# Weight casts, their stores, constants and state transfers re-queued, and attention begun four blocks later, in a hybrid decoder step on eight cores

**Profiler page.** One profiled execution on the slowest core, in us unless ns is written; L12 is line 12 of the kernel. 1 busy time (PEld: TensorE's weight loads), 2 busy tenths in 40 slices (PEclk: granted clock), 3 DMA queues, 4 the chain that ended last, 5 costly groups with the idle time before them and its releaser, 6 DMA issues.

```text
span 1772.3 us, 26576 instructions; the slowest of 8 cores (1753.4 to 1772.3 us)
## 1 busy us (share of the span) xinstructions
PE 1514.7 (85%) x8696; PEld 752.4 (42%) x8859; DVE 802.7 (45%) x1350; ACT 758.6 (43%) x1428; POOL 62.4 (4%) x110
## 2 busy tenths in 40 slices
PE   0187654999999987787999999999999999998897
PEld 0044322444444453333445554444444444444343
DVE  0134522554545544555644444545545554445223
ACT  0256523544544454322355444644454435443322
POOL 2000000000000000222000000000000000000000
PEclk9997887999999998988999999999999999999899
DMA  8703396996544446434552435543553455435231
GB/s 183 207 1 67 85 203 192 217 262 224 196 161 166 156 139 182 167 125 161 181 182 103 159 126 179 202 155 133 189 190 143 155 190 185 152 143 192 100 143 48
DMA packets 52916, 281.06 MB, mean 159 GB/s; under 512 B 10256, under 2 KB 11280, under 8 KB 26896
## 3 DMA queue, kind: packets, MB, share of 16 engines
q1 hardware_dynamic: 42544, 245.26, 38.2%
q0 software_dynamic: 10240, 34.08, 11.3%
HBM read 258.35 MB, written 48.63 MB: 173 GB/s over the span
## 4 chain that ended last, share of the span: by engine, by line
PE 56%; issue 13%; DMA 11%; DVE 9%; ACT 9%; POOL 1%; SPq 1%; DVEq 0%; ACTq 0%; another core or an unknown queue 0%; POOLq 0%
PE pb L1028 28%; PE pb L1063 22%; DMA s_wr<-wall 6%; ACT s_xnb L1211 4%; DVE s_XR L1494 4%; DMA s_XR<-x 3%; DMA ss<-region 2%; DVE s_bt L1417 2%; PE pb L1114 1%; PE pb L1037 1%; ACT s_tv L1213 1%; PE pb L1020 1%; DVE s_xnb L1396 1%; ACT s_Enb L1275 1%; ACT s_rs L1215 1%
## 5 line engine op out<-in xcount | busy, mean ns | idle before, releaser
L1028 PE MATMUL pb<-s_hnT,s_wr 128*128 128x512 bf16 x1980 | 482.4, 387 | 12.5 <-DVE s_kTz L1470 3.0
L1063 PE MATMUL pb<-s_wr,s_aT 128*128 128x512 bf16 x2009 | 482.6, 383 | 2.8 <-DVE s_aT L1488 0.6
L1250 ACT ACTIVATE s_aT<-pb 128x512 bf16<-128x512 f32 x256 | 152.2, 596 | 376.0 <-PE pb L1028 375.6
L1028 PEld LDWEIGHTS pb<-s_hnT,s_wr 128*128 128x128 bf16 x2048 | 198.2, 99 | 235.2 <-issue 25.7
L1063 PEld LDWEIGHTS pb<-s_wr,s_aT 128*128 128x128 bf16 x2048 | 198.7, 99 | 230.5 <-issue 12.9
L1494 DVE TENSOR_TENSOR s_XR<-pb,s_XR 128x512 f32<-128x512 f32 x320 | 216.1, 687 | 164.3 <-PE pb L1063 161.6
L1028 PE MATMUL pb<-s_xnT,s_wr 128*128 128x512 bf16 x1059 | 243.9, 383 | 4.8 <-DVE s_xnT L1409 1.8
L1211 ACT ACTIVATE s_xnb<-s_XR 128x1024 bf16<-128x1024 f32 x96 | 101.2, 1054 | 244.2 <-DVE s_XR L1494 190.7
L1028 PEld LDWEIGHTS pb<-s_xnT,s_wr 128*128 128x128 bf16 x1088 | 105.5, 99 | 129.3 <-issue 9.4
L1488 DVE TENSOR_TENSOR s_aT<-s_aT 128x512 bf16<-128x512 bf16 x128 | 54.8, 428 | 204.6 <-ACT s_aT L1250 204.1
L1020 PE MATMUL pb<-s_ident,s_xnb 128*128 128x128 bf16 x528 | 45.0, 235 | 111.4 <-DVE s_xnb L1396 111.4
(11 more groups left out here) (198 smaller groups left out, 1287.2 us busy)
## 6 DMA issues: line engine op xcount, KB each, us to landing
s_wr<-wbf SPq DMA_DIRECT2D x156, 1024.0 KB, 5.4
s_XR<-x SPq DMA_DIRECT2D x60, 512.0 KB, 7.9
s_wr<-wall POOLq DMA_DIRECT2D x23, 1024.0 KB, 16.6
wbf<-s_wr SPq DMA_DIRECT2D x23, 1024.0 KB, 15.1
y<-s_XR SPq DMA_DIRECT2D x32, 512.0 KB, 3.8
region<-st POOLq DMA_DIRECT2D x16, 256.0 KB, 4.0
ss<-region POOLq DMA_DIRECT2D x16, 256.0 KB, 2.8
s_wr<-wbf SPq DMA_DIRECT2D x6, 512.0 KB, 5.3
```

What stands on the lines that cost most here:

```text
L1028: i = e.matmul(pb, lhsT=W[:, k, st.col0:st.col0 + 128], rhs=M.xT[st.src][:, k, :], start=(k == 0), stop=(k == 7))
L1063: i = e.matmul(pb[:, 0:cols], lhsT=rows, rhs=W[:, k, 0:cols], start=(k == 0), stop=(k == 7))
L1250: e.activation(out=a, in_=M.pb[st.bk[0]], func=AF.Relu).then_inc(act.sems[taken(st.bk)[0]], 1)
```

**Old kernel.**

| what | value |
|---|---|
| median of 3 runs (lowest to highest) | 1774.11 us (1773.93 to 1774.67) |
| the profiled execution's own time / its span on the slowest core | 1773.33 us / 1772.3 us |
| spans of the eight cores | 1753.4 to 1772.3 us |
| mean granted TensorE clock, by core | 0.960 to 0.964 of full speed |
| TensorE matmul busy | 1514.7 us, 85% of the span |
| VectorE / ScalarE / GpSimd busy | 802.7 / 758.6 / 62.4 us |
| hardware queue / software queue | 245.26 MB, 38.2% / 34.08 MB, 11.3% of the 16 DMA engines |
| casts of chunks, GpSimd's queue | 23 of 1024 KB written, median 16.6 us to landing |
| stores of chunks, SyncE's queue | 23 of 1024 KB, median 15.1 us to landing |

**Computes.**

```python
def _layer(h, ln_mix, w_in, lb, hg_norm, sinks, w_out, ln_mlp, w_up, w_down, S0, ck=None, cv=None):
    xn = _rmsnorm(h, ln_mix)
    zq, zf, zi, zg, sq, sk, sv = _split(xn @ w_in)
    o_hg, S_new = _hgrn2(zq, zf, zi, zg, lb, hg_norm, S0)      # gated recurrence, 4 heads, state 128 x 128
    ...
    o_swa = _swa_prompt(q, k, v, sinks)                        # window of 128 keys; sample: _swa_sample with a cache
    h = h + jnp.concatenate([o_hg, o_swa], axis=-1) @ w_out
    u = _rmsnorm(h, ln_mlp) @ w_up                             # 1024 -> 4096
    h = h + jnp.square(jax.nn.relu(u)) @ w_down                # 4096 -> 1024
    return h, S_new, k_buf, v_buf
# one layer over the prompt (4096 tokens a core) and over the sample tokens (16 x 8 a core); a final _rmsnorm; inputs are float32
```

**Change tried.** The small constants are issued ahead of the first weight casts. Stores of cast chunks move to GpSimd's queue, each one or two casts later. Six chunks (14, 18, 22, 15, 19, 23) are cast from DRAM straight to the bf16 copy in DRAM: three behind the sixth cast, and one behind each of the next three. The x tiles of group 1 wait for the third cast. The state loads and stores of the sample tile move to SyncE's queue. The interleaved stages begin with four feed-forward blocks ahead of attention, before with none. The norms behind the output projection are placed at steps 1, 3, 5 of what follows, and the last eight feed-forward blocks of group 6 are kept for the norms of group 7.

```diff
+LEAD = 4
+AHEAD = (14, 18, 22, 15, 19, 23)
...
+def paced(P):
+
+    return P.raw[-2:-1] if P.raw else [P.x_of[i][0] for i in range(G)]
+
+
+def store_one(P):
+    cid, s, ready = P.to_store.pop(0)
+    P.add("w_store", cid=cid, slot=s, ready=ready)
+
+
+def w_ahead(P):
+
+    if not P.ahead:
+        return
+    cid = P.ahead.pop(0)
+    P.add("w_ahead", cid=cid, after=paced(P))
+    P.stored[cid] = P.tick("w_ahead%d" % cid, 16)
+    P.raw.append(P.stored[cid])
...
 def w_load(P, load):
...
     if cid in P.stored:
         P.ready_of[load] = P.tick("w_in%d" % s, 16)
+        while P.to_store:
+            store_one(P)
         P.add("w_load", cid=cid, slot=s, after=[P.stored[cid]] + after)
         P.slot_out[s] = []
     else:
         P.ready_of[load] = P.tick("w_cast%d" % s, 16)
-        held = P.raw[-2:-1] if P.raw else [P.x_of[i][0] for i in range(G)]
-        P.add("w_raw", cid=cid, slot=s, after=after + held, ready=P.ready_of[load])
+        P.add("w_raw", cid=cid, slot=s, after=after + paced(P))
         P.raw.append(P.ready_of[load])
-        P.add("w_store", cid=cid, slot=s, ready=P.ready_of[load])
+        if len(P.to_store) > 1:
+            store_one(P)
+        P.to_store.append((cid, s, P.ready_of[load]))
         P.stored[cid] = P.tick("w_store%d" % s, 16)
         P.slot_out[s] = [P.stored[cid]]
+        if len(P.raw) == 6:
+            w_ahead(P)
+            while P.to_store:
+                store_one(P)
+            w_ahead(P)
+            w_ahead(P)
+        elif len(P.raw) > 6:
+            w_ahead(P)
     P.slot_of[load] = s
...
     for _ in range(lead):
-        step("b", genB)
-    b0 = done["b"]
+        step("a", genA)
+    a0 = done["a"]
     while ok["a"] or ok["b"]:
-        fa = done["a"] / max(1e-6, total["a"])
-        fb = (done["b"] - b0) / max(1e-6, total["b"] - b0)
+        fa = (done["a"] - a0) / max(1e-6, total["a"] - a0)
+        fb = done["b"] / max(1e-6, total["b"])
...
     for q in range(16):
+        if q:
+            P.add("s_store", q=q - 1)
         R, Q = P.bank(), P.bank()
...
         load_x(P, n, n)
+    P.add("late_consts")
     w_prefetch(P)
-    P.add("late_consts")
...
     for n in range(G, 2 * G):
+        P.x_free[n] = P.raw[2:3]
         load_x(P, n, n)
...
-    for _ in spread(P, gen, pend, (0, 2, 4, 6)):
+    for _ in spread(P, gen, pend, (1, 3, 5)):
...
-            interleave(P, "a%d" % g, genA, genB)
+            rest = None
+            if g + 2 == NG:
+                rest = genA
+                genA = some(genA, 56)
+            interleave(P, "a%d" % g, genA, genB, LEAD)
...
-                for f, j, p in pend:
-                    f(j, p)
+                for _ in spread(P, rest, pend, (1, 3, 5)):
+                    pass
...
 def pool_program(pool, P, M, T):
...
+        elif st.kind == "w_store":
+            pool.wait_ge(*st.ready)
+            n = 2048 if st.cid == 5 else 4096
+            e.dma_start(out=T.wbf[st.cid][:, 0:n], in_=M.wring[st.slot][:, 0:n]).then_inc(pool.sems["w_store%d" % st.slot], 16)
+        elif st.kind == "w_ahead":
+            for h in st.after:
+                pool.wait_ge(*h)
+            e.dma_start(out=T.wbf[st.cid], in_=T.wall[st.cid]).then_inc(pool.sems["w_ahead%d" % st.cid], 16)
...
             q = st.q
-            for a in st.loads:
-                for h in st.free:
-                    pool.wait_ge(*h)
-                if a >= 3:
-                    pool.wait_ge("ss_out%d" % (a % 3), 16 * (a // 3))
-                e.dma_start(out=M.S0[a % 3], in_=T.st[a].rearrange("h d v -> d h v")).then_inc(pool.sems["s0_in%d" % (a % 3)], 16)
             for a in st.casts:
...
-            pool.wait_ge("s_sn", q + 1)
-            e.dma_start(out=T.ss[q].rearrange("h d v -> d h v"), in_=M.S0[q % 3]).then_inc(pool.sems["ss_out%d" % (q % 3)], 16)
...
 def sp_program(sp, P, M, T):
...
-        elif st.kind == "w_store":
-            sp.wait_ge(*st.ready)
-            n = 2048 if st.cid == 5 else 4096
-            e.dma_start(out=T.wbf[st.cid][:, 0:n], in_=M.wring[st.slot][:, 0:n]).then_inc(sp.sems["w_store%d" % st.slot], 16)
...
+        elif st.kind == "s_state":
+            for a in st.loads:
+                for h in st.free:
+                    sp.wait_ge(*h)
+                if a >= 3:
+                    sp.wait_ge("ss_out%d" % (a % 3), 16 * (a // 3))
+                e.dma_start(out=M.S0[a % 3], in_=T.st[a].rearrange("h d v -> d h v")).then_inc(sp.sems["s0_in%d" % (a % 3)], 16)
+        elif st.kind == "s_store":
+            q = st.q
+            sp.wait_ge("s_sn", q + 1)
+            e.dma_start(out=T.ss[q].rearrange("h d v -> d h v"), in_=M.S0[q % 3]).then_inc(sp.sems["ss_out%d" % (q % 3)], 16)
```

More of the change, by code:

```diff
@@ L23 @@
 NAT = 16
+LEAD = 4
 EPS = 1e-6
 RBYTES = 20608
-IN_CHUNKS = (2, 0, 1, 3, 4, 5)
+AHEAD = (14, 18, 22, 15, 19, 23)
 class St:
@@ L80, in __init__ @@
         self.raw = []
+        self.to_store = []
+        self.ahead = list(AHEAD)
         self.next = 0
@@ L700, in sample_items @@
         yield 1.0
+    P.add("s_store", q=15)
     M = P.bank()
@@ L793, in make_plan @@
                 nxt = B
-                for _ in spread(P, in_steps(P, nxt, g + 2, xr, S.x_ready if g + 2 == GS else None, S), pend, (0, 2, 4, 6, 8)):
+                for _ in spread(P, in_steps(P, nxt, g + 2, xr, S.x_ready if g + 2 == GS else None, S), pend, (1, 3, 5)):
                     pass
@@ L855 @@
             + ["y_out%d" % i for i in range(NX + 1)] + ["w_in%d" % i for i in range(NSLOT)] + ["w_cast%d" % i for i in range(NSLOT)]
-            + ["w_store%d" % i for i in range(NSLOT)] + ["s0_in%d" % i for i in range(3)] + ["ss_out%d" % i for i in range(3)])
+            + ["w_store%d" % i for i in range(NSLOT)] + ["w_ahead%d" % i for i in AHEAD] + ["s0_in%d" % i for i in range(3)] + ["ss_out%d" % i for i in range(3)])
 WORK_SEMS = (["filled%d" % i for i in range(8)] + ["taken%d" % i for i in range(8)]
```

**Forecast.** TensorE was taken to bound the span once weights are in, but loads and two queues' issue order the first 300 us; 45 + 25 + 15 + 10 = 95 us saved takes 1774 to 1679 us, range 1640 to 1712.

**Effect.** Change in run time: -5.6%.

The changed kernel takes 1675.06 us (median) against 1774.39 us for the kernel before in the same comparison: a ratio of 0.9441, 95% interval 0.94 to 0.9482. The profiled execution spans 1674.9 us on its slowest core. Executions in which all cores of one die ran at a lower clock, some per cent longer, are left out of every time and ratio given here.

A forecast was written before the change was run, and what follows sets the result against it.

The forecast's parts named there:

- The start: Before the first projection: constants issued first let the projection follow the casts, ending near 78 instead of 129 us; 45 us saved.
- The first feed-forward stage: First feed-forward stage: stores leave the x tile's queue, ending TensorE's 37.8 us wait; less for casts, 25 us saved.
- The sample stage: Sample tile's stage: moving state loads and stores off GpSimd's queue frees about half of TensorE's 32.3 us wait; 15 us.
- Late attention and the regrouped tail: Late start of attention and the regrouped tail: counted together at 10 us saved, an allowance without a row.
- The way named for a slower result: Six DRAM-to-DRAM casts, 18 us each without overlap, delay awaited chunks by 110 us; about 1790 us; slower: chance 0.03.

**Why the prediction was right in the sum and wrong in a term.**

The main cause of the measured gain is shown: in the kernel before, small constants stood on an in-order queue behind six stores that waited for weight casts. Moving only the constants to the front took the kernel before from 1778.7 to 1722.5 us (ratio 0.9682), 56 of about 99 us. The first norms do not read these constants. In ScalarE's program two short steps on them stand ahead of the norms, so a second in-order program passed the wait on. The chain of waits of the kernel before:

```profile
73.83 1.28 ACT L1222
75.33 1.05 ACT s_xnb L1211 x2
```

L1222 computes from the constant that lands last, at 72 us, and the norms (L1211) run right behind it, although the first four x tiles had landed by 12.5 us.

The start, predicted at 45 us because the projection would follow the casts and end near 78 us: right, mechanism and size. The projection did end at about 78 us, the first output projection came 49.3 us earlier, and nothing of it was given back: the later casts are released by the slots of that projection and moved with it (with the constants alone moved, the first of them behind the first output projection is issued 14.6 us after its start, against 14.7 us before). In the changed kernel the constants' place alone should not matter, since the stores have left their queue; by the program's order either move is enough for the constants, but no run took the constants back alone.

The first feed-forward stage (from the first to the second output projection), predicted at 25 us because an x tile, behind which TensorE waited 37.8 us, would no longer land behind a chunk store: this step failed. The stage gained 10.6 us, and the tile's early arrival is not what shortened it. Without the six casts from DRAM to DRAM it took 197.2 us, as much as before (195.0 us), with the tile free: six waits for weight casts, 28.5 us together, stood in place of the one for the tile, and 27 us instead of 7 us of the stage's work ran at the lower level of TensorE's clock. With the chunk stores put back on the queue that loads x, and the six casts kept, TensorE waited 13.7 us for the tile and no longer for casts, and the stage stayed at 181.0 us against 184.4 us; that run is no clean test, since its stage began 24.4 us later. Behind the wait for the tile lay a second one of nearly the same price: the back-to-back casts, which now stand in the chain in its place. The forecast took a third off the tile's wait for the casts, where all of it had to go. What shortened the stage, by 12.8 us, is that six of the casts are done ahead of use, while the slots are held and the DMA has room (from 80 to 160 us its share is 0.33 and 0.39 without them, 0.98 and 0.97 with them).

What the moved stores do buy, which the forecast did not name: with the stores back on the x queue and the six casts running, the x tiles of group 1 are issued behind the stores and land after 36.6 us; with the constants alone moved, and no such casts beside them, they land after 9.0 us. That makes the first output projection 24.4 us later. So the move guards the first gain from the casts made ahead; over moving the constants alone it is no gain of its own (first output projection at 151.2 us in the changed kernel, at 148.2 us with the constants alone moved).

The sample stage (from the third to the fourth output projection), predicted at 15 us as half of the 32.3 us that TensorE waited for GpSimd's state casts: right mechanism, and the wait is indeed halved (16.0 us left), but the step gained 22.3 us. TensorE's idle time in it fell from 49.8 to 34.0 us, as forecast; its work, the same matmuls, also took 209.5 us instead of 218.2, since 22 us of it instead of 33 us ran at the lower level of the clock (medians of the cores). Putting the state transfers back on GpSimd's queue undid both (53.8 us idle, 218.0 us of work) and cost 26.9 us.

Late attention and the regrouped tail, an allowance of 10 us without a row: the tail alone gave 12.7 us, and taking the eight kept blocks and the lead away gave 12.4 of them back in the last two steps. The four-block lead itself is worth about nothing: without it three steps lost 6.9 us together, and the two around the sample tile gained 7.0 us. What the new places of the norms are worth was not measured.

So the sum came out, 95 against 97.5 us by steps, because a term 14 us too large met three that were 4, 7 and about 5 us too small. The largest term was earned; that the errors of the others cancel is luck. The way named for a slower result, casts from DRAM to DRAM holding up the casts TensorE waits for, did not happen on balance: without them the first feed-forward stage was 12.8 us longer.

**What to carry to other kernels.**

On an in-order queue, ask of every small transfer what waits stand ahead of it: a few kilobytes behind a store that waits for a cast cost some 50 us of start. Ask the same of the engines' programs: here the norms did not need the late constants, only stood behind steps that did. Before a wait is counted as a gain, look at what the same engine would wait for next; here the weight casts made the stage as long as the x tile had. Work that fills an idle DMA stretch pays, but it slows the loads that fall into it, so those must be issued ahead of it.

**What the runs showed of the hardware.**

A transfer's time to landing depended on what ran beside it: the same 512 KB x tiles landed 9.0 us after issue (median) with little else in flight, and 36.6 us after with DRAM-to-DRAM casts of GpSimd's queue and two chunk stores in flight. The Trainium skill, "DMA: Bandwidth & Descriptors", section "SWDGE vs HWDGE vs iDMA", states that each engine takes turns between the queues of software and hardware descriptors; these two medians agree in so far as the plain loads got no precedence over the casts.

A cast from DRAM to DRAM took about as long to land as a cast into SBUF, 22.5 against 20.1 us (medians). The changed kernel's DMA issues (out<-in, queue, count, KB each, median us to landing):

```profile
s_wr<-wall POOLq DMA_DIRECT2D x17, 1024.0 KB, 20.1
wbf<-s_wr POOLq DMA_DIRECT2D x17, 1024.0 KB, 22.6
...
wbf<-wall POOLq DMA_DIRECT2D x6, 1024.0 KB, 22.5
```

A chunk that goes through a slot takes a cast and a store (the first two rows); a chunk cast ahead takes the cast to DRAM (the third row) and one more load of the bf16 copy (6.4 us median).

How TensorE waited showed in its clock. In the first feed-forward stage one wait of 37.8 us left 7 us of the stage's work at the lower of the clock's two levels (granted share 0.5); with six waits of at most 9.4 us, 28.5 us together, 27 us of the same work ran at it (medians of the cores; the kernel before, and the changed kernel without the casts made ahead).
